# Short convolution's C and x projections by seven products of halves, gates moved into the queries' block, sample caches loaded later

**Profiler page.** One profiled execution on the slowest core, in us unless ns is written; L12 is line 12 of the kernel. 1 busy time (PEld: TensorE's weight loads), 2 busy tenths in 40 slices (PEclk: granted clock), 3 DMA queues, 4 the chain that ended last, 5 costly groups with the idle time before them and its releaser, 6 DMA issues.

```text
span 929.2 us, 16790 instructions
## 1 busy us (share of the span) xinstructions
PE 918.9 (99%) x6895; PEld 835.2 (90%) x6895; DVE 651.8 (70%) x1060; ACT 443.0 (48%) x793; POOL 164.6 (18%) x195
## 2 busy tenths in 40 slices
PE   8999999999999999999999999999999999999998
PEld 7899888999988877798788999999999998888886
DVE  6726888866888755743667999999999998445321
ACT  7634454645675543645554534444444445333310
POOL 0072101101845330000002222122222220000000
PEclk9999999999999999999999999999999999999999
DMA  9624143124204183345705222222222224312221
GB/s 322 214 89 147 47 157 117 47 74 145 87 4 136 65 265 123 121 152 209 245 1 204 92 74 69 86 92 91 91 91 92 86 65 182 108 68 91 90 80 57
DMA packets 75490, 106.34 MB, mean 114 GB/s; under 512 B 2798, under 2 KB 54166, under 8 KB 75030
## 3 DMA queue, kind: packets, MB, share of 16 engines
q1 hardware_dynamic: 75414, 105.27, 33.8%
HBM read 94.89 MB, written 10.37 MB: 113 GB/s over the span
## 4 chain that ended last, share of the span: by engine, by line
PE 91%; DVE 4%; ACT 3%; issue 1%; DMA 1%; POOL 1%; SPq 0%; DVEq 0%; ACTq 0%
PE bank L1274 8%; PE bank L1272 8%; PE bank L1273 8%; PE bank L558 6%; PE bank L559 6%; PE bank L560 6%; PE bank L519 6%; PE bank L520 6%; PE bank L521 6%; PE bank L487 5%; PE bank L584 2%; PE bank L585 2%; PE bank L586 2%; PE bank L505 2%; PE bank L507 2%; PE bank L506 2%
## 5 line engine op out<-in xcount | busy, mean ns | idle before, releaser
L2236 DVE TENSOR_TENSOR wlo<-wraw,whi 128x2048 fp32r<-128x2048 f32 (+1 forms) x56 | 126.1, 2252 | 100.3 <-ACT whi L1681 91.7
L1681 ACT ACTIVATE whi<-wraw 128x2048 fp32r<-128x2048 f32 (+1 forms) x58 | 109.3, 1885 | 95.4 <-PE bank L560 70.2
L519 PE MATMUL bank<-hhi,whi 128*128 128x320 f32 x352 | 115.3, 328 | 0.0
L521 PE MATMUL bank<-hhi,wlo 128*128 128x320 f32 x352 | 108.7, 309 | 0.0
L520 PE MATMUL bank<-hlo,whi 128*128 128x320 f32 x352 | 108.7, 309 | 0.0
L519 PEld LDWEIGHTS bank<-hhi,whi 128*128 128x128 f32 x352 | 66.2, 188 | 4.1 <-issue 2.6
L520 PEld LDWEIGHTS bank<-hlo,whi 128*128 128x128 f32 x352 | 66.2, 188 | 1.6 <-issue 1.0
L521 PEld LDWEIGHTS bank<-hhi,wlo 128*128 128x128 f32 x352 | 66.1, 188 | 0.0
L558 PE MATMUL bank<-whi,hhi 128*128 128x512 f32 x150 | 58.4, 389 | 0.0
L559 PE MATMUL bank<-wlo,hhi 128*128 128x512 f32 x150 | 58.4, 389 | 0.0
L560 PE MATMUL bank<-whi,hlo 128*128 128x512 f32 x150 | 58.3, 389 | 0.0
(11 more groups left out here) (501 smaller groups left out, 2657.6 us busy)
## 6 DMA issues: line engine op xcount, KB each, us to landing
wraw<-in_w_in SPq DMA_DIRECT2D x13, 1024.0 KB, 5.5
wraw<-in_w_gate SPq DMA_DIRECT2D x11, 1024.0 KB, 5.1
wraw<-in_w_up SPq DMA_DIRECT2D x11, 1024.0 KB, 5.2
wraw<-in_w_down SPq DMA_DIRECT2D x10, 1024.0 KB, 5.0
kTs<-in_cache_sb_k SPq DMA_DIRECT2D x8, 512.0 KB, 4.7
vraw<-in_cache_sb_v SPq DMA_DIRECT2D x8, 512.0 KB, 5.1
wraw<-in_w_mix_out SPq DMA_DIRECT2D x4, 1024.0 KB, 7.6
kmT<-in_cache_mem_k SPq DMA_DIRECT2D x8, 512.0 KB, 6.1
```

The source lines that it names most:

```text
L519: T.matmul(o, wh[:, k, cs], hhi[:, k, hs], start=(k == 0), stop=False)
L521: ins = T.matmul(o, wl[:, k, cs], hhi[:, k, hs], start=False, stop=(k == KD - 1))
L1681: V(wv(whi, i), wv(wraw, i), ACT.Copy).then_inc(s["w_hi_ready"], 1)
L2236: V.tensor_tensor(wv(wlo, i), wv(wraw, i), wv(whi, i).bitcast(F32), ALU.subtract)\
```

**Old kernel.**

| | before |
|---|---|
| time, median of 3 runs | 931.03 us |
| profiled execution, its own time | 930.92 us |
| its span in the trace | 929.2 us |
| TensorE busy (matmul) | 918.9 us, 99% |
| VectorE busy | 651.8 us, 70% |
| ScalarE busy | 443.0 us, 48% |
| GpSimd busy | 164.6 us, 18% |
| chain that ended last, TensorE's share | 91% |
| matmuls | 6895 |
| granted TensorE clock | 1.00 |

**Reference program.**

```python
h = rmsnorm(x, norm_mix_g)
gq, gk, gv, gz, gb, ga, sB, sC, sx, cq, ck, cv = split_cols(h @ w_in)   # sB, sC, sx: 256 columns each
...
u, sc_buf_new = causal_dwconv(sC * sx, sc_buf, sc_conv_w)               # width 3
y_b = group_rmsnorm(sB * u, SC_GROUPS, sc_norm_g)
```

**Patch.** The C and x blocks are computed as a 2 x 2 by 2 x 2 product of halves (features halved, columns halved, tokens halved) with seven products and additions instead of eight products. VectorE makes three sums of each weight block and four sums of the tokens; the token sums are made in place of `xT`, which holds h in float32, so the gates' matmuls, which read `xT`, go between the two halves of the queries' block. ScalarE and VectorE cut the sums into hi and lo. VectorE adds the products into `scC` and `yb`; the short convolution reads x from `yb`, now at units 7 and 8. The products of C use banks 2, 6, 7, those of x banks 0, 1, 2, and the transposes banks 3, 4, 5, 0, 1. The first eight sample cache loads (4 keys, 4 values) are issued after the last product of x.

```diff
+        FRONT_ORDER = (2, 1, 0, 3)
+        FRONT_RAW = {"sC": 1, "sx": 3}
+        FRONT_SUM = 4
+        FRONT_PART = {"sC": 1, 0: 2, 1: 3, 2: 4, 3: 5, "sx": 6}
+        FRONT_STEPS = (("p1", "00"), ("p7", "p6"), ("p5", "01"), ("10",))
...
@@ TensorE
-            across(("cq", 0), B_CQ, hhi, hlo, ready=lambda c, k: pe.wait_ge(s["hlo_ready"], k + 1) if c == 0 else None)
+            across(("cq", 0), B_CQ, hhi, hlo, cs=(0,), ready=lambda c, k: pe.wait_ge(s["hlo_ready"], k + 1))
... (gates' matmuls, as before)
+            ring[0] = "cq"
+            across(("cq", 0), B_CQ, hhi, hlo, cs=(1,))
+            def front_products(name, i, step):
+                wh, wl = wv(whi, i), wv(wlo, i)
+                if step == 0:
+                    lo_cut(pe, i)
+                for what in FRONT_STEPS[step]:
+                    o = bank[take((name, what), at="front" if name == "sC" else "bulk")][:, 0:HALF]
+                    if what == "p1":
+                        w, a = (corner(wh, 0, 0), corner(wl, 0, 0)), (quarter(hhi, 0, 0), quarter(hlo, 0, 0))
+                    elif what == "00":
+                        w, a = (corner(wh, 1, 0), corner(wl, 1, 0)), (quarter(hhi, 0, 1), quarter(hlo, 0, 1))
+                    elif what == "p7":
+                        pe.wait_ge(s["front_lo"], FRONT_PART[0])
+                        w, a = (corner(wh, 0, 1), corner(wl, 0, 1)), (fhi[2], front_sum(xTr, 2))
+                    elif what == "p6":
+                        pe.wait_ge(s["front_lo"], FRONT_PART[name])
+                        pe.wait_ge(s["front_lo"], FRONT_PART[1])
+                        w, a = (fth[name][:, 1], ftl[name][:, 1]), (fhi[1], front_sum(xTr, 1))
+                    elif what == "p5":
+                        pe.wait_ge(s["front_lo"], FRONT_PART[2])
+                        w, a = (fth[name][:, 0], ftl[name][:, 0]), (fhi[0], front_sum(xTr, 0))
+                    elif what == "01":
+                        w, a = (fth[name][:, 2], ftl[name][:, 2]), (quarter(hhi, 1, 1), quarter(hlo, 1, 1))
+                    else:
+                        pe.wait_ge(s["front_lo"], FRONT_PART[3])
+                        w, a = (corner(wh, 1, 1), corner(wl, 1, 1)), (fhi[3], front_sum(xTr, 3))
+                    for k in range(half_block):
+                        T.matmul(o, w[0][:, k, :], a[0][:, k, :], start=(k == 0), stop=False)
+                        T.matmul(o, w[0][:, k, :], a[1][:, k, :], start=False, stop=False)
+                        ins = T.matmul(o, w[1][:, k, :], a[0][:, k, :], start=False, stop=(k == half_block - 1))
+                    done(ins, (name, what))
             for u, (name, i, c, h) in enumerate(UNITS):
-                unit(name, i, c, h)
-                if u == 1:
+                if u < 8:
+                    front_products(name, i, u % 4)
+                else:
+                    unit(name, i, c, h)
+                if u == 0:
+                    ring[0] = "turns"
                     turn_gates()
                     turn_keys()
+                    ring[0] = "woven"
@@ loads
-                if i == B_SC:
-                    filled(sp, ("rx", 1))
-                    load_k(0)
-                    load_v(0)
-                    load_k(1)
-                if i == B_SX:
-                    load_v(1)
-                    for bt in range(2, 4):
+                if i == B_QKV[2]:
+                    filled(sp, ("sx", "10"))
+                    for bt in range(4):
                         load_k(bt)
                         load_v(bt)
@@ ScalarE: order of the work (front_weights: cut_hi of the block and of its three sums; front_tokens: hi of one token sum)
+            front_weights("sC", B_SC)             # before the statistics of the memory tokens
-            cut_hi(B_SC)
             for c in range(2):
+                if c == 1:
+                    front_tokens(0)
+                    front_tokens(1)
                 ... (copies of the queries)
+            front_first("sC")                     # p1 to fu
+            front_tokens(2)
+            front_tokens(3)
+            front_weights("sx", B_SX)
+            keys_out()
             for u, (name, i, c, h) in enumerate(UNITS):
-                if c == 0 and h == 0:
+                if c == 0 and h == 0 and u > 0:
                     cut_hi(i + 1)
+                if u == 4:
+                    front_first("sx")
@@ VectorE: order of the work
+            def front_weights(name, i):
+                t, w = fraw[name], wv(wraw, i)
+                dve.wait_ge(w_loaded[i % 3], 16 * (i // 3 + 1))
+                passed(dve, B_CK[1])
+                V.tensor_tensor(t[:, 0], corner(w, 0, 1), corner(w, 0, 0), ALU.subtract)
+                V.tensor_tensor(corner(w, 0, 1), corner(w, 1, 1), corner(w, 0, 1), ALU.subtract).then_inc(s["front_raw"], 1)
+                dve.wait_ge(s["front_raw"], FRONT_RAW[name])
+                link(V.tensor_tensor(t[:, 1], corner(w, 1, 1), t[:, 0], ALU.subtract))
+                V.tensor_tensor(t[:, 2], corner(w, 1, 0), t[:, 1], ALU.subtract).then_inc(s["front_raw"], 1)
+            def front_outputs(name, step):
+                if step == 0:
+                    evacuated(dve, (name, "p1"))
+                    b, ins = front_add(name, "00", front_out(name, 0, 0), fu[:, :])
+                    ins.then_inc(bank_free[b], 1)
+                elif step == 1:
+                    b, ins = front_add(name, "p6", front_out(name, 1, 0), fu[:, :])
+                    ins.then_inc(bank_free[b], 1)
+                    evacuated(dve, (name, "p6"))
+                    b, ins = front_add(name, "p7", front_out(name, 0, 1), front_out(name, 1, 0))
+                    ins.then_inc(bank_free[b], 1)
+                    evacuated(dve, (name, "p7"))
+                elif step == 2:
+                    ... (p5 twice, 01 once)
+                else:
+                    ... (10 once)
+            front_weights("sC", B_SC)
+            front_weights("sx", B_SX)
             cut_lo(B_SC)
+            ... (gT copies, moved up)
+            front_tokens()                        # four sums of 128 x 1280 elements, in place in xT
+            front_weights_lo("sC")                # one subtraction of 128 x 1536
+            front_tokens_lo(0)                    # one subtraction of 128 x 1280 each
+            front_tokens_lo(1)
+            front_outputs("sC", 0)
+            front_tokens_lo(2)
+            front_tokens_lo(3)
             ... (queries' blocks, as before)
+            cut_lo(B_SX)
             for u, (name, i, c, h) in enumerate(UNITS):
+                if 0 < u < 8:
+                    front_outputs(name, u % 4)
+                    if u == 1:
+                        front_weights_lo("sx")
-                if h == 1 and name == "sx":
-                    short_conv(c)
-                elif h == 1 and ct >= 0:
+                if u in (7, 8):
+                    short_conv(u - 7)
+                if h == 1 and ct >= 0:
                     gdn_conv(ct)
```

More of the change, by code:

```diff
@@ L177, in hybrid_step @@
         half_block = KD // 2
+        xTr = at("xTr", [P, KD, TOK], R3, F32R)
+        fhi = [at(f"fhi{n}", [P, half_block, HALF], o, F32R)
+               for n, o in enumerate((R3 + KD * TOK * 4, R3 + KD * TOK * 4 + 5120, R3 + KD * TOK * 4 + 10240, RF))]
+        FT_AT = {"sC": (R0, R0 + 6144), "sx": (EARLY, EARLY + 6144)}
+        fraw = {n: at(f"fraw_{n}", [P, 3, half_block, P], o[0]) for n, o in FT_AT.items()}
+        ftl = {n: at(f"ftl_{n}", [P, 3, half_block, P], o[0], F32R) for n, o in FT_AT.items()}
+        fth = {n: at(f"fth_{n}", [P, 3, half_block, P], o[1], F32R) for n, o in FT_AT.items()}
+        fu = at("fu", [P, HALF], R0 + 15456)
         S_HI = [EARLY + 5120 * n for n in range(3)] + [R0 + 14848]
@@ L278, in hybrid_step @@
             "alo_ready", "out_sb", "out_mk", "out_mv", "out_rows", "out_frows", "out_pstate", "out_sstate",
-            "quarters", "s_raw", "s_hi", "s_lo", *[f"t{n}_{k}" for n in ("raw", "hi", "lo") for k in ("gate", "up")],
+            "front_raw", "front_hi", "front_lo", "quarters", "s_raw", "s_hi", "s_lo", *[f"t{n}_{k}" for n in ("raw", "hi", "lo") for k in ("gate", "up")],
             "rows_kept", "rows_back", "tap_ready", "out_y", "dve_chain", "act_chain", "pool_chain")}
@@ L334, in hybrid_step @@
         use = {}
-        rings = {"all": tuple(range(8)), "main": (0, 1, 2, 3, 4, 5), "long": (6, 7), "bulk": (0, 1, 2), "woven": (3, 4, 5), "few": (0, 1), "cq": (5, 7, 0, 1), "out": (0, 1, 2, 3, 4), "sums": (5, 6, 7), "tail": (5, 6, 7, 0, 1, 2, 3, 4), "gdn": (2, 3, 4, 5, 6, 7)}
+        rings = {"all": tuple(range(8)), "main": (0, 1, 2, 3, 4, 5), "long": (6, 7), "bulk": (0, 1, 2), "woven": (3, 4, 5), "few": (0, 1), "cq": (5, 7, 0, 1), "out": (0, 1, 2, 3, 4), "sums": (5, 6, 7), "tail": (5, 6, 7, 0, 1, 2, 3, 4), "gdn": (2, 3, 4, 5, 6, 7), "front": (2, 6, 7), "turns": (3, 4, 5, 0, 1)}
         ring_at = {name: 0 for name in rings}
@@ L378, in corner, with front_sum, front_out @@
```

(99 more changed lines are left out.)

**After the run.** Slower: a run takes 0.51% more time than it did.

| | before | after |
|---|---|---|
| time, median | 930.69 us (6 runs) | 935.43 us (6 runs, 934.61 to 936.15) |
| ratio to before | | 1.0051, 95% interval 1.0041 to 1.0061 |
| profiled execution / its span | 930.92 / 929.2 us | 934.61 / 932.9 us |
| TensorE busy, matmuls | 918.9 us, 6895 | 917.6 us, 6871 |
| VectorE / GpSimd busy | 651.8 / 164.6 us | 678.5 / 173.2 us |

The kernel became 4.7 us slower, although 24 matmuls are gone. Of the six executions the three with a mean granted clock of 0.998 took 934.6 to 935.1 us, the three with 0.996 took 935.7 to 936.2 us; the profiled one is the quickest of them.

A forecast was written before the change was run, and what follows sets the result against it. The prediction took TensorE to bound the kernel around the change, with VectorE mostly idle from 41 to 73 us. Its terms, 3.5 - 1.9 - 0.1, gave 1.5 us gained; it forecast 929.5 us, range 926.8 to 933.0.

The forecast's parts named there:

- The gain of 3.5 us for 24 matmuls: C and x blocks: two blocks of 96 matmuls become two of 84, all on the path, 3.5 us gained.
- VectorE frees the bank of p7 at about 67 us: C block: VectorE's listed work, starting at 41 us, reaches the addition freeing that bank at about 67 us.
- TensorE waits 1.5 to 2 us there: Before product 01: TensorE, done with p5 at 65.3 us, waits about 1.5 to 2 us for p7's bank.
- The sum: Whole kernel: 3.5 - 1.9 - 0.1 = 1.5 us gained.
- The x block costs no wait, since VectorE has room again: x block: VectorE has room again; no wait was put there.
- The caches' late load costs nothing: After the x block: cache loads come well before the sample items; no cost was put on them.
- The rival of 934 us: C and x blocks: VectorE's chain 4 us later, p7, p6, 01 wait, convolution delays next block; slower side 0.21.

**Why the prediction was wrong.**

929.5 us was predicted, in a range of 926.8 to 933.0; the kernel takes 935.43 us. The main cause is that the additions which free TensorE's banks stand late in VectorE's list at two places, one behind the other. In the C block they stand behind a cut of weights: TensorE waits 3.7 us (64.2 to 67.9) and runs the next twelve matmuls at half clock. In the x block they stand behind attention weights that wait for GpSimd's constants until 78.6 us. With the C additions moved ahead the kernel took 937.34 us, with the constants built early 934.53, with both 930.77, against 935.43 for the change and 930.53 to 930.69 for the kernel before. In the trace some 7.6 us are lost (3.7 of waiting and 1.4 of half clock in the C block, 0.8 in the x block, 1.7 from 98 us on), against the 3.5 us that the missing matmuls give back.

- **The gain of 3.5 us for 24 matmuls: right as far as TensorE's own work goes.** Starts are 0.147 us apart in both kernels, and with both gates gone TensorE works through 63 to 83 us without a pause.
- **VectorE frees the bank of p7 at about 67 us: right within a microsecond, in part by luck.** The addition runs from 67.35 to 67.84 us. The order of the list held, and most durations nearly (1.48 us for 1280 elements, 2.28 for 2048). But the durations listed add up to 66.0 us, not 67, and by them TensorE would have waited 0.7 us; the low parts of the token sums took 6.3 us instead of 5.6, and an addition and two small copies, about 1 us, were not in the list.
- **TensorE waits 1.5 to 2 us there: mis-sized.** The wait is 3.7 us. TensorE came at 64.2 us, not 65.3 (it ended the queries at 53.2 us, not 54.1, of which some 0.6 us is the difference of two executions, and the transposes took 2.1 us, not 2.4), and VectorE's end was 0.8 us later than put. In a difference of two sums both small errors went the same way and doubled it.
- **The sum had no clock.** After the wait the granted clock is 0.51 for 3.3 us, which costs twelve times (0.265 - 0.147) = 1.4 us in the profiled execution. In the kernel with the constants built early, idle matmuls put into the wait kept the clock at 1.00, and the next block began 1.5 us earlier; of that 0.7 us were left at 288 us. Executions of the changed kernel with a lower mean clock (0.996) take a microsecond more than those with 0.998.
- **The x block costs no wait, since VectorE has room again: this step failed.** It counted VectorE's own work and not what it waits for. GpSimd's constants ended at 66 us before and, with a late start and slower operations, at 78 us after. VectorE handles its list in order, so the x block's additions started at 81.45 us. In the changed kernel this costs TensorE only 0.8 us, since the wait in the C block hides it: with the C additions moved ahead of the cut, VectorE's wait for GpSimd grew from 4.55 to 7.54 us and TensorE waited 3.9 and 1.3 us instead.
- **The caches' late load costs nothing: right.** Alone in the kernel before it gives 930.40 us.
- **The rival of 934 us** (VectorE's list runs 4 us late, so p7, p6 and 01 all wait, and the short convolution delays the next block) had nearly the size of the result but not its way: p7 and p6 did not wait. Its last part is real: with the short convolution at units 7 and 8, VectorE is busy for 14.58 of 15 us from 100 to 115 us (12.18 before), and TensorE loses 1.7 us in short waits from 98 to 216 us. With both gates removed and the convolution's taps left out as well the kernel took 929.94 us instead of 930.77, about a microsecond less. That shows VectorE's load to cost about that much; how much of it is the convolution's move and how much the new additions was not tried.

Even without the two gates the change is no gain (930.77 us). In that kernel some 2 us go into the late waits and some 2 us into the early constants themselves: the constants, built early, run beside VectorE's preparation of the tokens and make it 2.4 us late, GpSimd then zeroes the queries' tile later, and the queries are copied 3.8 us later. Building the constants at another time was not tried.

**What to carry to other kernels.**

When work moves from the bounding engine to one that runs a list in order, write down for each bank or buffer which instruction frees it and all that stands ahead of it, waits for third engines included. Take away one gate only together with the next: here one mend alone made the kernel slower by 1.9 us, and two gave 4.7 us back. Look also at what the moved work will run beside: the constants built early took away a gate and made VectorE 2.4 us late. A wait of a few microseconds on TensorE has to be booked with the half clock behind it; here 3.7 us cost 5.1 at that place, though not all of it need reach the end.

**What the runs showed of the hardware.**

- GpSimd and VectorE slow each other. Six mask selections took 2.50 us while VectorE was mostly idle and 6.75 us while it ran two-input operations on SBUF, and the whole chain of constants 29.8 instead of 20.3 us. GpSimd's spans are rough, but from the first selection's start to the next operation's it is the same, 2.56 and 6.81 us. VectorE's own durations grew less: two subtractions of 1280 elements took 3.21 us beside these selections and 2.89 us in the kernel with both edits, where GpSimd was idle at that time. Beside GpSimd's two-input operations, with the constants built early, VectorE's subtractions of 640 elements took 1.08 instead of 0.82 us. The Trainium skill, "SBUF — State Buffer", section "SBUF: two separate sides", describes one port pair that both engines share as an exclusive lock, also for a VectorE operation with two SBUF inputs against a GpSimd one that reads SBUF; these rows agree in that each is slower beside the other, and do not show the lock itself.
- TensorE's clock fell to half behind waits of 3.1, 3.7 and 3.9 us, in each of the three profiled executions that had one, and once behind three waits of 1.1 us in all, between 58.9 and 60.9 us. Three other kernels with the same three waits kept the full clock there in their profiled executions. No run here takes those three waits away alone.
